# Hybrid decoder layer: the context half's x is loaded in two layouts, without TensorE transposes, and the scaling of x moves behind the evacuations at the launch

### What does this kernel compute?

```python
def rmsnorm(x, g):
    xf = x.astype(jnp.float32)
    y = xf * lax.rsqrt(jnp.mean(xf * xf, axis=-1, keepdims=True) + EPS)
    return (y * g.astype(jnp.float32)).astype(x.dtype)

def mixer_layer(h, ...):              # h = rmsnorm(x, g_pre), x is (tokens, 2048)
    proj = h @ w_in                   # w_in is (2048, 15360)
    ...                               # convolution, HGRN2 and attention branches
    f = lb + (1.0 - lb) * jax.nn.sigmoid(hf.astype(jnp.float32))
    v = hi.astype(jnp.float32).reshape(N, L, HGRN_HEADS, HGRN_DV)
    o, S_new = hgrn2_scan(q, f, v, S0)
    ...
    return merged @ w_out, new_tail, S_new.astype(S0.dtype)
```

### What was edited?

The context half's x comes in twice: with tokens on partitions, from which only the sum of squares is taken, and from a second input, laid out on the host with features on partitions. GpSimd multiplies the latter by g_pre into bfloat16 tiles `xg`. VectorE makes a diagonal float32 matrix of the 128 values of 1/rms, TensorE multiplies it by a matrix of ones (one float32 product a tile), which spreads 1/rms over all partitions, and VectorE multiplies `xg` by that into `hTp`. The feature layout uses `xt0` and `xt1`; the token layout uses `xt2` alone. The scaling of x becomes a step of its own, "NX", which stands behind "NT" in the loop over tiles 3 to 8, and a tile's turn on TensorE comes after the third quarter of the product, where it was after the second.

```diff
+    xf_d = din("xprev_f", (8, P, D))
+    ones_ff = g0.at("ones_ff", (P, P), F32)
...
     for j in range(3):
         put("NA", j)
+        put("NX", j)
         put("NT", j)
...
     for j in range(3, 9):
         put("NA", j + 2)
         put("V", 0, j)
         put("NT", j + 1)
+        put("NX", j + 2)
     put("I")
     put("NA", 11)
+    put("NX", 11)
...
             if b < 2 and nt < 17:
                 put("NA", nt + 2)
+                put("NX", nt + 2)
                 nt += 1
...
+    xg = [Region(181 + 4 * i, 185 + 4 * i).at("xg%d" % i, (P, KC, P), BF16) for i in (1, 0)]
+    diag = [Region(11 + i, 12 + i).at("diag%d" % i, (P, P), F32) for i in range(2)]
...
         # TensorE, turn(i)
-            for k in range(KC):
-                ins = e.transpose(out=tp[i % 2][:, k, :], in_=xn[i % 3][:, k * P:(k + 1) * P], identity=ident_bf)
-                if k % 8 == 7:
-                    ins.then_inc(nt_pe, 1)
+            if i >= 9:
+                e.matmul(out=rows[i % 2], lhsT=ones_ff, rhs=diag[i % 2], start=True, stop=True).then_inc(nt_pe, 1)
+            else:
+                for k in range(KC):
+                    ins = e.transpose(out=tp[i % 2][:, k, :], in_=xn[i % 3][:, k * P:(k + 1) * P], identity=ident_bf)
+                    if k % 8 == 7:
+                        ins.then_inc(nt_pe, 1)
...
                     quarter(j, 0)
                     quarter(j, 1)
+                    quarter(j, 2)
                     turn(j + 1)
-                    quarter(j, 2)
                     quarter(j, 3)
...
         # ScalarE, "NA"
-                e.wait_ge(x_in[i % 3], 16 * (i // 3 + 1))
+                b = i % 3 if i < 9 else 2
+                e.wait_ge(x_in[b], 16 * (i // 3 + 1 if i < 9 else i - 5))
...
-                e.activation(out=xn[i % 3], in_=xt[i % 3], func=AF.Square, accum_out=g3[:, 0:1]).then_inc(n_act, 1)
+                e.activation(out=xn[b], in_=xt[b], func=AF.Square, accum_out=g3[:, 0:1]).then_inc(n_act, 1)
...
         # VectorE, "NX" (was in "NA")
                 e.wait_ge(n_act, 3 * i + 3)
+                if i >= 9:
+                    e.wait_ge(c_in, 16)
+                    e.tensor_scalar(out=diag[i % 2], in0=ident_f, scalar1=gstat[:, 3 * i + 2:3 * i + 3], scalar2=None, op0=ALU.mult).then_inc(nx_dve, 1)
+                else:
+                    e.tensor_scalar(out=xn[i % 3], in0=xt[i % 3], scalar1=gstat[:, 3 * i + 2:3 * i + 3], scalar2=None, op0=ALU.mult).then_inc(nx_dve, 1)
...
         # VectorE, "NT", i >= 9
-                    e.wait_ge(nt_pe, 2 * i + 2)
-                    e.tensor_tensor(out=dst, in0=tp[i % 2], in1=g16.to_broadcast([P, KC, P]), op=ALU.mult).then_inc(ne_dve, 1)
+                    e.wait_ge(nt_pe, 18 + i - 8)
+                    e.wait_ge(xg_pool, i - 8)
+                    e.tensor_tensor(out=dst, in0=xg[i % 2], in1=rows[i % 2].unsqueeze(1).to_broadcast([P, KC, P]), op=ALU.mult).then_inc(ne_dve, 1)
...
         # GpSimd, "NA", 9 <= i < 17
+                p = i - 9
+                e.wait_ge(x_in[p % 2], 16 * (4 + p // 2))
+                if p < 2:
+                    e.wait_ge(nt_pe, 16)
+                else:
+                    e.wait_ge(ne_dve, i - 1)
+                e.tensor_tensor(out=xg[i % 2], in0=xt[p % 2].rearrange("p (k t) -> p k t", k=KC), in1=g16, op=ALU.mult).then_inc(xg_pool, 1)
...
         # SyncE, loads of x
+            if i < 9:
+                if i >= 3:
+                    e.wait_ge(nx_dve, i - 2)
+                e.dma_start(out=xt[i % 3], in_=x_d[i * P:(i + 1) * P, :]).then_inc(x_in[i % 3], 16)
+                continue
+            p = i - 9
+            if p == 0:
+                e.wait_ge(nx_dve, 7)
+            elif p == 1:
+                e.wait_ge(nx_dve, 8)
+            else:
+                e.wait_ge(xg_pool, p - 1)
+            e.dma_start(out=xt[p % 2], in_=xf_d[p]).then_inc(x_in[p % 2], 16)
+            if p == 0:
+                e.wait_ge(nx_dve, 9)
+            else:
+                e.wait_ge(n_act, 3 * (i - 1) + 1)
+            e.dma_start(out=xt[2], in_=xp_d[p * P:(p + 1) * P, :]).then_inc(x_in[2], 16)
```

More of the change, by code:

```diff
@@ L165, in build_program @@
     put("NA", 3)
+    put("NX", 3)
     put("V", 0, 0)
@@ L169, in build_program @@
     put("NA", 4)
+    put("NX", 4)
     put("V", 0, 2)
@@ L550, in build_program @@
     with contextlib.ExitStack() as st:
+        rows = []
+        for i in range(2):
+            rows.append(st.enter_context(nc.psum_tensor("rows%d" % i, [P, 512], F32))[:, 0:P])
+            st.enter_context(nc.psum_tensor("over%d" % (20 + i), [P, 512], F32))
+    with contextlib.ExitStack() as st:
         pat = st.enter_context(nc.psum_tensor("pat", [P, 4, P], F32))[:]
@@ L581, in build_program @@
     x_in = [S("x_in%d" % i) for i in range(3)]
-    ss_dve, ss_pe, n_act, nx_dve, ne_dve, nt_pe = S("ss_dve"), S("ss_pe"), S("n_act"), S("nx_dve"), S("ne_dve"), S("nt_pe")
-    nh_dve = S("nh_dve")
+    ss_pe, n_act, nx_dve, ne_dve, nt_pe = S("ss_pe"), S("n_act"), S("nx_dve"), S("ne_dve"), S("nt_pe")
+    nh_dve, xg_pool = S("nh_dve"), S("xg_pool")
     d_pe, v_act, pv_act, f_act, q_dve, pf_act, g_act, g_dve, go_dve = S("d_pe"), S("v_act"), S("pv_act"), S("f_act"), S("q_dve"), S("pf_act"), S("g_act"), S("g_dve"), S("go_dve")
@@ L741, in front @@
                 warm(64)
-                e.wait_ge(i_dve, 6)
+                e.wait_ge(i_dve, 7)
                 turn(0)
@@ L811, in front @@
             elif kind == "SS":
-                e.wait_ge(ss_dve, 1)
+                e.wait_ge(cvi_dve, 2)
                 e.matmul(out=st1[:, 0:MP + 32], lhsT=cvc[:, V_SUM:V_SUM + P], rhs=sums, start=True, stop=True)
@@ L1028, in front @@
                 e.matmul(out=pss, lhsT=ones_bf, rhs=sq, start=True, stop=True).then_inc(R_pe, 1)
-        e.wait_ge(i_dve, 5)
+        e.wait_ge(i_dve, 6)
         for s in steps:
@@ L1046, in front @@
                 g3 = gstat[:, 3 * i:3 * i + 3]
-                e.wait_ge(x_in[i % 3], 16 * (i // 3 + 1))
-                if i >= 3:
+                b = i % 3 if i < 9 else 2
+                e.wait_ge(x_in[b], 16 * (i // 3 + 1 if i < 9 else i - 5))
+                if 3 <= i < 9:
                     e.wait_ge(nt_pe, 2 * i - 4)
-                e.activation(out=xn[i % 3], in_=xt[i % 3], func=AF.Square, accum_out=g3[:, 0:1]).then_inc(n_act, 1)
+                elif i == 9:
+                    e.wait_ge(nt_pe, 18)
+                elif i > 9:
+                    e.wait_ge(n_act, 3 * i - 2)
+                e.activation(out=xn[b], in_=xt[b], func=AF.Square, accum_out=g3[:, 0:1]).then_inc(n_act, 1)
                 e.wait_ge(n_act, 3 * i + 1)
@@ L1056, in front @@
             elif kind == "I":
-                e.wait_ge(i_dve, 7)
+                e.wait_ge(i_dve, 8)
                 e.activation(out=lbc[:, 8:16], in_=lbc[:, 0:8], func=AF.Exp).then_inc(i_act, 1)
@@ L1062, in front @@
                 e.activation(out=lbc[:, 8:16], in_=lbc[:, 8:16], func=AF.Exp, scale=-1.0).then_inc(i_act, 1)
-                e.wait_ge(i_dve, 9)
+                e.wait_ge(i_dve, 10)
             elif kind == "V":
@@ L1339, in front @@
             kind = s[0]
-            if kind == "NA" and s[1] < 17:
+            if kind == "NX" and s[1] < 17:
                 i = s[1]
                 e.wait_ge(n_act, 3 * i + 3)
-                e.tensor_scalar(out=xn[i % 3], in0=xt[i % 3], scalar1=gstat[:, 3 * i + 2:3 * i + 3], scalar2=None, op0=ALU.mult).then_inc(nx_dve, 1)
+                if i >= 11:
+                    e.wait_ge(nt_pe, 18 + i - 10)
+                if i >= 9:
[3 more added lines that the diff above has]
+                    e.tensor_scalar(out=xn[i % 3], in0=xt[i % 3], scalar1=gstat[:, 3 * i + 2:3 * i + 3], scalar2=None, op0=ALU.mult).then_inc(nx_dve, 1)
             elif kind == "I":
@@ L1365, in front @@
                 else:
-                    e.wait_ge(nt_pe, 2 * i + 2)
-                    e.tensor_tensor(out=dst, in0=tp[i % 2], in1=g16.to_broadcast([P, KC, P]), op=ALU.mult).then_inc(ne_dve, 1)
+                    e.wait_ge(nt_pe, 18 + i - 8)
+                    e.wait_ge(xg_pool, i - 8)
+                    e.tensor_tensor(out=dst, in0=xg[i % 2], in1=rows[i % 2].unsqueeze(1).to_broadcast([P, KC, P]), op=ALU.mult).then_inc(ne_dve, 1)
                 if i == 16:
-                    e.tensor_tensor(out=hT[:, :, 0:TAIL], in0=tp[i % 2][:, :, P - TAIL:P], in1=g16.to_broadcast([P, KC, TAIL]), op=ALU.mult).then_inc(ne_dve, 1)
+                    e.tensor_tensor(out=hT[:, :, 0:TAIL], in0=xg[i % 2][:, :, P - TAIL:P], in1=rows[i % 2][:, P - TAIL:P].unsqueeze(1).to_broadcast([P, KC, TAIL]), op=ALU.mult).then_inc(ne_dve, 1)
             elif kind == "C":
@@ L1651, in front @@
                 e.wait_ge(u_in[1], 256)
-                e.tensor_copy(out=sums, in_=st1[:, 0:MP + 32]).then_inc(ss_dve, 1)
+                e.tensor_copy(out=sums, in_=st1[:, 0:MP + 32]).then_inc(cvi_dve, 1)
             elif kind == "LF":
@@ L1686, in dve_program @@
```

(12 more changed lines are left out.)

### What does the profiler show before the change?

The page is one execution under the profiler, slowest core; times in us unless marked ns, Lnnn a source line. Parts: engine busy times, 40 slices in busy tenths (PEclk is TensorE's granted clock), DMA queues, the critical chain, the costliest instruction groups (busy, mean ns, idle before and its releaser), DMA issues.

```text
span 1571.7 us, 31067 instructions; the slowest of 8 cores (1562.9 to 1571.7 us)
## 1 busy us (share of the span) xinstructions
PE 1530.0 (97%) x11104; PEld 898.0 (57%) x11104; DVE 599.1 (38%) x1070; ACT 561.6 (36%) x1164; POOL 205.8 (13%) x319
## 2 busy tenths in 40 slices
PE   6799999999999999999999999999999999999997
PEld 4455555556666666655555666666666666665443
DVE  3665443565452444354334422222222222222253
ACT  3565655675554455543233311111111111111222
POOL 0001000342441111111110000001001001001000
PEclk8999999999999999999999999999999999999999
DMA  9843641558887999989795353434433433538672
GB/s 237 231 119 50 99 68 28 126 131 168 165 173 156 191 166 151 155 152 182 127 160 99 53 122 61 77 65 63 79 62 65 78 61 64 98 68 161 148 254 81
DMA packets 69027, 188.36 MB, mean 120 GB/s; under 512 B 12144, under 2 KB 22640, under 8 KB 64112
## 3 DMA queue, kind: packets, MB, share of 16 engines
q0 software_dynamic: 39824, 118.51, 47.6%
q1 hardware_dynamic: 29056, 67.86, 13.6%
HBM read 278.94 MB, written 22.54 MB: 192 GB/s over the span
## 4 chain that ended last, share of the span: by engine, by line
PE 93%; DMA 4%; DVE 1%; issue 1%; ACT 1%; SPq 0%; DVEq 0%; ACTq 0%; POOLq 0%
PE dps L690 85%; DMA xt<-x 2%; PE dps L799 1%; DMA wu<-wt 1%; PE dps L734 1%; PE pu L1023 1%; ACT xs L1051 1%; PE tp L724 1%; PE asc L690 0%; PE aav L690 0%; PE sav L690 0%; PE ssc L907 0%; DMA S0f<-shgrn 0%; PE axp L880 0%; PE pss L1028 0%
## 5 line engine op out<-in xcount | busy, mean ns | idle before, releaser
L690 PE MATMUL dps<-hT,wu 128*128 128x384 bf16 (+2 forms) x5376 | 922.8, 327 | 2.6 <-DMA wu<-wt 1.1
L690 PEld LDWEIGHTS dps<-hT,wu 128*128 128x128 bf16 x5376 | 514.7, 98 | 349.2 <-issue 7.6
L1252 ACT ACTIVATE gt<-dps,cols 128x384 f32<-128x384 f32 x144 | 83.6, 580 | 464.3 <-PE dps L690 464.3
L1705 POOL DMA_DIRECT2D wu<-wt x136 | 75.1, 554 | 913.7 <-PE dps L690 839.0
L1611 DVE SCALAR_TENSOR_TENSOR tt<-gt,dps 128x384 f32<-128x384 f32 x96 | 53.3, 555 | 261.8 <-PE dps L690 261.8
L690 PE MATMUL dps<-wu,merged 128*128 128x512 bf16 x576 | 124.5, 379 | 0.0
L690 PEld LDWEIGHTS dps<-wu,merged 128*128 128x128 bf16 x576 | 56.4, 98 | 67.8
L1609 DVE SCALAR_TENSOR_TENSOR acc<-gt,dps 128x384 f32<-128x384 f32 x48 | 26.6, 555 | 145.7 <-PE dps L690 145.7
L690 PE MATMUL dps<-aconv,wu 128*128 128x384 bf16 x384 | 70.3, 326 | 0.0
L690 PE MATMUL dps<-ob,wu 128*128 128x384 bf16 x384 | 70.3, 326 | 0.0
L690 PE MATMUL dps<-ao,wu 128*128 128x384 bf16 x384 | 70.3, 326 | 0.0
(11 more groups left out here) (221 smaller groups left out, 1594.8 us busy)
## 6 DMA issues: line engine op xcount, KB each, us to landing
wu<-wt POOLq DMA_DIRECT2D x136, 512.0 KB, 6.9
wu<-w_proj POOLq DMA_DIRECT2D x48, 256.0 KB, 5.6
xt<-x SPq DMA_DIRECT2D x9, 1024.0 KB, 12.6
xr<-x SPq DMA_DIRECT2D x9, 1024.0 KB, 10.4
xt<-xprev SPq DMA_DIRECT2D x8, 1024.0 KB, 7.5
S0f<-shgrn SPq DMA_DIRECT2D x32, 256.0 KB, 4.2
hgrn_s<-S0f SPq DMA_DIRECT2D x32, 256.0 KB, 3.1
wu<-w_kv POOLq DMA_DIRECT2D x16, 512.0 KB, 10.6
```

Of the source, the lines that this page charges most:

```text
L690: ins = e.matmul(out=out, lhsT=l, rhs=r, start=(i == 0), stop=(i == n - 1))
L1252: e.activation(out=gt[n % 2], in_=dps[bank_of[d_no[s]]][:, 0:384], func=AF.Tanh, scale=0.5, bias=cols[:, C_BGATE + i * 16 + f:C_BGATE + i ...
L1705: e.dma_start(out=view, in_=src).then_inc(sem, 16)
```

### What were the times without the change?

| | us |
|---|---|
| median of 3 runs (lowest to highest) | 1572.18 (1571.48 to 1574.99) |
| the profiled execution's own time | 1573.23 |
| its span (slowest core, core 5) | 1571.7 |
| TensorE busy in the span | 1530.0 (97%) |
| VectorE, ScalarE, GpSimd busy | 599.1, 561.6, 205.8 |
| x of the core's own tiles, 9 loads of 1024 KB, median to landing | 12.6 |
| x of the context half, 8 loads of 1024 KB, median to landing | 7.5 |

### Did it help?

Slower: a run takes 0.87% more time than it did.

The changed kernel took 1586.64 us in the median (1586.17 to 1589.93) against 1572.3 us for the kernel before: 14.3 us more, a ratio of 1.0087 (95% interval 1.0057 to 1.0116). The forecast was 1581 us, between 1570 and 1591.

What follows compares the result with a forecast made beforehand. TensorE was taken to bound the kernel, with turn and launch gains lost to waiting loads: a product 14 us late, smaller turns giving back 3, 8 late at best landings, so about 9 us slower: 1581 us, between 1570 and 1591.

Steps and rivals of the forecast that it cites:

- the chain of waiting loads: Context half's token loads: one buffer, 8.2 to 9.5 us a tile, so TensorE's product at 95.94 starts near 110, 14 us late.
- the launch: Behind the launch: evacuating tile 8 before scaling tile 9 starts the last launch product, at 71.48, some 5 us sooner.
- the turns: Context half on TensorE: eight turns of 0.89 us become one float32 product each, estimated 0.25 us; about 5 us saved.
- its rival: Landings stay near 5 us or banks hide the square's wait; about 8 us saved, 1564 us; chance of faster 0.13.
- VectorE and GpSimd have room: Whole kernel: the two engines were taken to have room for the change; no cost given.
- the smaller turns behind that product: Context half behind the product at 95.94: five smaller turns give back 3 us; later squares lag less, add nothing.
- Doubled bytes: Loads of x: twice the bytes in flight, so a tile takes rather 9.5 us of the 8.2 to 9.5.

### Why the forecast had the sign right and the size within its range, and missed a second cause

**The main cause.** The changed kernel is 14.3 us slower because the context half's new part costs 20.8 us, of which the new order at the launch, worth 6.4 us by itself (1565.84 us with it alone, 1572.3 us without), hides a third. The 20.8 us have three parts. The first: ScalarE's squares wait for the token layout's loads, which have one buffer. The second: GpSimd's multiplications by g_pre hold VectorE's copies and scalings. The third: the token layout's bytes, and the weight loads that come late beside them. Taken away one after another: with the squares taken from a tile that is there already, and all loads still made, the kernel took 1579.3 us (7.4 us back); with the token loads not made at all 1576.2 us (3.0 more, hardly clear of the spread of the runs); with GpSimd's product cut to one sixteenth as well 1564.2 us (12.0 more). Together that is all of the 20.8 us and 1.6 us besides.

The first two parts nearly add up: 7.4 us for the squares alone, 5 us for GpSimd's cut alone (1580.3 and 1582.3 us), 13.4 us for both (1573.2 us). The second and the third hide each other: GpSimd's cut is worth 6.1 us with the token loads made but not waited for and 12.0 us without them, and leaving out the token loads is worth 3.0 us with GpSimd's product whole and 8.9 us with it cut.

**Right: the chain of waiting loads.** The forecast said that with one buffer each token load waits for the square of the tile before, that a tile then takes 8.2 to 9.5 us, and that the product of TensorE behind the fifth square of the context half, which had started at 95.94 us, starts near 110. Measured: the first five squares 8.2 to 9.1 us apart, each waiting for its load, and that product at 108.73 us in the same core (108.46 in another). The landing was 6.1 to 9.3 us on this chain, the square and its read-out 2.0. With GpSimd's hold taken away the kernel took 1580.3 and 1582.3 us, the forecast's 1581 us for the loads without a hold.

Some of this closeness is luck, as errors cancel. The forecast leaned to 9.5 us a tile and had the fifth square end near 109; the mean was 8.6 us, and it ended at 105.7. It allowed 1 us from there to the product, where the kernel before had 3.6 (92.37 to 95.94) and the changed one 2.7. And in core 2 that product waited for a held copy of VectorE as well, which ended last by 0.38 us. The total of 9 us slower was then 5 us short.

**Right: the launch.** An earlier last launch product, by some 5 us, was forecast. With the order alone it started 6.4 us earlier in the mean of the cores (at 62.17 instead of 71.48 us in the core that was the slowest before, 2 us earlier in one that had been early), and the whole kernel gained 6.4 us. In the changed kernel the gain was lost at once: TensorE waited 10.67 us for 1/rms of the context half's first tile, of which 3.1 us are the hold of the scaling of `diag`.

**Right: the turns.** A float32 product for the 16 transposes was put at 0.25 us; the chain of waits has 0.22 to 0.28 us against 0.89, so 0.6 us a tile. With the waits for loads, the token loads and 15/16 of GpSimd's product taken away TensorE came to the next stage 5.9 us earlier than with the launch order alone (138.1 against 143.9 us, mean of the cores), so the forecast 5 us are there. Only 1.6 us of them reached the kernel's time: four cores kept them, and in the four slowest a later wait of TensorE at the start of the sample attention took them back (4.2 to 4.9 us). Why that wait appears was not tried. That this kernel's 1564.2 us is the figure the forecast had for its rival, only saved turns and earlier launch, is therefore in part chance.

**Wrong: "VectorE and GpSimd have room".** By busy time they had, with 39% and 15% of the span. But while GpSimd multiplies a tile by g_pre, VectorE's copies and scalings from SBUF to SBUF do not run beside it; its instructions that read PSUM do (0.35 us for a copy in the midst of such a product). A copy of three elements took 3.3 us instead of 0.17 us and ended with GpSimd's product, four times between 92 and 138 us; with the product cut to one sixteenth, 0.17 us again at the same places. This fits what the Trainium skill states in "SBUF — State Buffer", section "Who interferes with whom": VectorE and GpSimd share one pair of ports, "whoever issues first gets the shared pair for the whole instruction", and copy and tensor_scalar are among the operations that can claim it. The trace agrees in both kinds: the scaling of `diag`, a tensor_scalar, took 3.38 us instead of 0.29.

**Wrong: that the smaller turns behind that product give back 3 us and later squares add nothing.** In core 5, the slowest before, the product behind the fifth square was 12.8 us late (108.73 against 95.94), and the first product of the next stage, the context half's gates, 16.3 us late (167.58 against 151.28): the delay grew by 3.5 us where it should have shrunk by 3. Two more held copies stood in that stretch, with a wait of 2.00 us behind them, and a weight load that TensorE waited 2.31 us for. And often a stop was followed by slow products: 16 products that take 2.76 us at full clock took 4.44 us in core 2 after waits of 2.34 and 2.02 us, and 5.21 us after one of 4.19; in core 5 they took 2.76 us after waits of 2.34 and 2.00, so it does not follow each stop. In the slice from 60 to 80 us, with the stop of 10.67 us, core 2 was granted 0.71 of the full clock, and 1.00 in the kernel before. The two groups of 4.44 us stand on that core's chain of waits and make 3.4 us of its delay at the next stage, 19.4 us (166.08 against 146.67). The forecast priced waits at their length alone.

**Doubled bytes.** The forecast used them only to lengthen landings. They also cost through a queue: GpSimd issues the weight loads, and it now stands waiting for feature tiles. With the squares waiting for no load and GpSimd's product cut, a weight load went out at 95.49 us, right behind a feature tile that GpSimd had waited 6.90 us for, and TensorE waited 12.14 us for it. Without the token loads that wait fell to 0.3 us, and the time from 1573.2 to 1564.2 us. In the changed kernel itself TensorE waited little for weights, 0.2 us in core 2 and 2.3 us in core 5, since it was late anyway. But in core 5, the last to reach the next stage, the chain of waits does run through such a load. It was issued right behind a product of GpSimd and took 13.29 us from issue to landing:

```profile
106.42 13.29 DMA wu<-wt
```

### What carries over to other kernels?

When a change takes buffers from a stream of loads, write its chain down as landing plus the work that frees the buffer, per tile, and compare it with the pace at which the bottleneck engine used the tiles; here squares 8.6 us apart on average (69.39 to 103.82 us) against 6.1 before (66.23 to 90.47), and a faster launch only made the wait longer. Work moved to an engine that looks idle is to be checked for what it holds: look in the trace for small copies on VectorE that run beside long GpSimd products, and for DMA issues that stand behind the new waits in that engine's queue. And where costs run side by side, one experiment that takes away one of them can understate it: GpSimd's cut looked worth 5 us at first and 12 us once the token loads were gone. Take them away in more than one order.

### What did the runs show of the hardware?

- A VectorE copy of 128x3 float32, 0.17 us alone, took 3.32 to 3.33 us in cores 2 and 5 of the changed kernel beside a GpSimd product of 128x2048, and ended 0.01 to 0.04 us behind it. A tensor_scalar of 128x128 took 3.38 us instead of 0.29. A VectorE copy of 128x384 out of PSUM that began within such a product took 0.35 us in all seven cores where it happened, as it did alone.
- The hold works the other way too: GpSimd's product took 3.60 us by itself, and 4.12 us when a VectorE scan with two inputs in SBUF had begun just before it (scan at 101.85 for 0.95 us, product at 102.08). That a VectorE instruction with two SBUF inputs contends with GpSimd's reads is stated in "SBUF — State Buffer" of the Trainium skill, section "Who interferes with whom"; the trace agrees, by some 0.5 us.
- VectorE's evacuation of 128x2048 took 2.28 us in both kernels: before with the large input in PSUM and g_pre, one value a block, from SBUF, after with the large input in SBUF and 1/rms from PSUM.
